# Latent attention: angles between projection slices, four heads first, the other keys inside the head loop

## What was changed

- `proj_rows` takes a function that is called after each slice. Through it the angles are computed on VectorE after slices 2, 3 and 4 of its loop, and the sine and the load of the root table stand on ScalarE after slice 5. Before, they stood behind the loop.
- The transposes of the latents are preceded by three filler products (`busy=(3, 0)`).
- `up` is split into products and moves, and `norms` into sums, roots and scaled keys. The sums and the root of the first key group stand earlier in the streams.
- The odd ones of the first nine jobs, and job 10, are emptied by VectorE.
- Only nine jobs stand ahead of the first scores. The second group's keys are scaled at step 1 of the head loop and transposed at step 2; the scores of head 4 stand at the end of step 3. One filler product stands at step 1.
- The two late slices of the next projection stand at steps 0 and 5, instead of both at step 1.

```diff
@@ -453,7 +453,7 @@
                     for s in range(npairs):
                         products(0, s)
 
-        def proj_rows(w, nk, width, k0=0, parts=None, b0=0, free=None, events=None, split=None, ahead=2):
+        def proj_rows(w, nk, width, k0=0, parts=None, b0=0, free=None, events=None, split=None, ahead=2, between=None):
 
 
             A0, AW = open_units(nk)
...
 
+            @block.vector
+            def _(dve):
+                for k in range(nk - 2 + ahead):
+                    lo_unit(dve, 0, k + 2, A0)
+                    if between:
+                        between(k, dve=dve)
+
             @block.scalar
             def _(act):
                 for k in range(nk - 2 + ahead):
                     hi_unit(act, 0, k + 2, AW, A0)
-
-            @block.vector
-            def _(dve):
-                for k in range(nk - 2 + ahead):
-                    lo_unit(dve, 0, k + 2, A0)
+                    if between:
+                        between(k, act=act)
...
-        def late_units():
+        def late_unit(j):
 
             A0, AW, nk = last_units
 
             @block.scalar
             def _(act):
-                for k in range(nk, nk + 2):
-                    hi_unit(act, 0, k, AW, A0)
+                hi_unit(act, 0, nk + j, AW, A0)
...
+
+            def angles_between(k, dve=None, act=None):
+                if dve and k == 2:
+                    dve.wait_ge(misc_loaded, 64)
+                    V(dve, dve.tensor_copy(small[:, 22:24], pos_i))
+                    for t in range(NT):
+                        V(dve, dve.tensor_scalar(ang[:, t * 32:t * 32 + 32], freq, small[:, 22 + t:23 + t], None, ALU.mult))
+                    V(dve, dve.tensor_scalar(turns, ang, 1.0 / (2 * math.pi), None, ALU.mult))
+                if dve and k == 3:
+                    V(dve, dve.tensor_scalar(turns, turns, 12582912.0, None, ALU.add))
+                    V(dve, dve.tensor_scalar(turns, turns, -12582912.0, None, ALU.add))
+                    c1 = 6.28125
+                    c2 = round((2 * math.pi - c1) * 2 ** 21) / 2 ** 21
+                    c3 = 2 * math.pi - c1 - c2
+                    for c in (c1, c2, c3):
+                        V(dve, dve.scalar_tensor_tensor(ang, turns, -c, ang, ALU.mult, ALU.add))
+                if dve and k == 4:
+                    V(dve, dve.tensor_scalar(ang, ang, 3.1415925, -3.1415925, ALU.min, ALU.max))
+                    V(dve, dve.tensor_copy(arg[:, 64:128], ang))
+                    V(dve, dve.scalar_tensor_tensor(ang, ang, -1.0, ang, ALU.mult, ALU.min))
+                    m["arg"] = done("dve", dve.tensor_scalar(arg[:, 0:64], ang, math.pi / 2, None, ALU.add))
+                if act and k == 5:
+                    act.wait_ge(dve_done, m["arg"])
+                    m["cs"] = done("act", act.activation(cs[:, :, :, :], arg.rearrange("p (a b c) -> p a b c", a=2, b=2), ACT.Sin))
+                    act.wait_ge(dve_done, eps_set[0])
+                    act.activation(junk[:, :], eps[:, 0:1], ACT.Sqrt)
+
+            proj_rows(a["odd_w_in"][0], KC, 704, parts=((0, QR), (QR, 704)), events=latent, split=counts["xp"] - KC,
+                      between=angles_between)
 
             @block.gpsimd
             def _(pool):
...
                                                                      None, ALU.mult))
             transpose_split(lambda t, k: cp[:, t, k * P:k * P + P],
                             lambda k: pc("q_a", k) if k < 3 else pc("kv_a", k - 3), nk=5,
-                            waits=[([(dve_done, m["diag", t])], []) for t in range(NT)], barrier=False,
+                            waits=[([(dve_done, m["diag", t])], []) for t in range(NT)], barrier=False, busy=(3, 0),
                             by=lambda t, k: diags[:, t, k // 3, :])
...
 
-            def up(b0, w, nk, width, k0, parts, targets, sq, name, g, **how):
-
-                ready = proj_rows(w, nk, width, k0=k0, parts=parts, b0=b0, free=m.get((name, g - 1)), **how)
+            ready = {}
+
+            def moves(b0, parts, targets, sq, name, g):
 
                 @block.scalar
                 def _(act):
-                    act.wait_ge(a_used, ready)
+                    act.wait_ge(a_used, ready[name, g])
                     if g == 0 and name == "kv":
                         act.wait_ge(pool_done, x_free[0])
                     for t in range(NT):
@@ -2270,13 +2271,21 @@
                             for dst, lo, hi in targets:
                                 m[name, g] = done("act", act.activation(dst[:, t, two, :], src[:, :, lo:hi], ACT.Copy))
 
-            def q_up(g, **how):
-                up(0, wq[:, g * 768:g * 768 + 768], 3, 768, 0, ((0, 384), (384, 768)),
-                   ((qn, 0, NOPE), (qr, NOPE, QK)), (sqq, QK), "q", g, **how)
-
-            def kv_up(g, **how):
-                up(4, wkv[:, g * D:g * D + D], 2, D, 3, ((0, HALF), (HALF, D)),
-                   ((kn, 0, NOPE), (vv, NOPE, 2 * NOPE)), (sqk, NOPE), "kv", g, **how)
+            q_parts, kv_parts = ((0, 384), (384, 768)), ((0, HALF), (HALF, D))
+
+            def q_products(g, **how):
+                ready["q", g] = proj_rows(wq[:, g * 768:g * 768 + 768], 3, 768, k0=0, parts=q_parts, b0=0,
+                                          free=m.get(("q", g - 1)), **how)
+
+            def q_moves(g):
+                moves(0, q_parts, ((qn, 0, NOPE), (qr, NOPE, QK)), (sqq, QK), "q", g)
+
+            def kv_products(g, **how):
+                ready["kv", g] = proj_rows(wkv[:, g * D:g * D + D], 2, D, k0=3, parts=kv_parts, b0=4,
+                                           free=m.get(("kv", g - 1)), **how)
+
+            def kv_moves(g):
+                moves(4, kv_parts, ((kn, 0, NOPE), (vv, NOPE, 2 * NOPE)), (sqk, NOPE), "kv", g)
 
             def q_rotary(g):
 
...
                     dve.wait_ge(act_done, m["q", g])
...
 
-            def norms(g):
-
-
-                four = slice(4 * g, 4 * g + 4)
+            def k_sums(g):
 
                 @block.vector
                 def _(dve):
...
+
+            def roots(g):
 
                 @block.scalar
                 def _(act):
                     z = stats[:, g, :, :, :].rearrange("p a b c -> p (a b c)")
                     act.wait_ge(dve_done, m["hs", g])
                     m["hr", g] = done("act", act.activation(z, z, ACT.Sqrt, scale=1.0 / QK, bias=eps[:, 0:1]))
+
+            def scaled_keys(g):
+                four = slice(4 * g, 4 * g + 4)
 
                 @block.vector
                 def _(dve):
...
 
             last_in = {}
 
+            def on_vector(n):
+                return n % 2 == 1 if n < 9 else n == 10
+
             def run_jobs():
 
-
                 todo = [(n, j) for n, j in enumerate(jobs) if n not in m]
-
-                @block.tensor
-                def _(pe):
-                    for n, (src, dst, gain, ready, b) in todo:
+                for n, (src, dst, gain, ready, b) in todo:
+
+                    @block.tensor
+                    def _(pe):
                         for which, count in ready:
                             pe.wait_ge(which, count)
                         if b in last_in:
-                            pe.wait_ge(act_done, last_in[b])
+                            pe.wait_ge(*last_in[b])
                         for e in range(2):
                             for t in range(NT):
                                 ins = pe.transpose(bank[b][:, e * T + t * P:e * T + t * P + P], src(t, e), ident[:, :])
                         m[n] = done("pe", ins)
-                        last_in[b] = chain["act"] + 1 + n - todo[0][0]
-
-                @block.scalar
-                def _(act):
-                    for n, (src, dst, gain, ready, b) in todo:
-                        act.wait_ge(pe_done, m[n])
-                        m["job", n] = done("act", act.activation(dst, bank[b][:, :].rearrange("p (a t) -> p a t", a=2), ACT.Copy,
-                                                                 scale=pc(gain) if gain else 1.0))
-
-            q_up(0, split=latents)
+                    view_of = bank[b][:, :].rearrange("p (a t) -> p a t", a=2)
+
+                    if on_vector(n):
+                        @block.vector
+                        def _(dve):
+                            dve.wait_ge(pe_done, m[n])
+                            m["job", n] = done("dve", dve.tensor_scalar(dst, view_of, pc(gain) if gain else 1.0, None, ALU.mult))
+                        last_in[b] = (dve_done, m["job", n])
+                    else:
+                        @block.scalar
+                        def _(act):
+                            act.wait_ge(pe_done, m[n])
+                            m["job", n] = done("act", act.activation(dst, view_of, ACT.Copy, scale=pc(gain) if gain else 1.0))
+                        last_in[b] = (act_done, m["job", n])
+
+            q_products(0, split=latents)
+            q_moves(0)
             q_rotary(0)
-            kv_up(0)
+            kv_products(0)
```

(59 more changed lines are left out.)

## What the kernel has to compute

```python
def _mla_mixer(h, cos, sin, w_in, q_a_norm, kv_a_norm, w_q_up, w_kv_up, q_norm, k_norm, w_out):
    p = h @ w_in                                          # 1024 -> 384 + 256 + 64
    c_q, c_kv, k_pe = jnp.split(p, (Q_RANK, Q_RANK + KV_RANK), axis=-1)
    q = (_rmsnorm(c_q, q_a_norm) @ w_q_up).reshape(B, T, 8, 192)
    kv = (_rmsnorm(c_kv, kv_a_norm) @ w_kv_up).reshape(B, T, 8, 256)
    k_nope, v = kv[..., :128], kv[..., 128:]
    k = jnp.concatenate([k_nope, jnp.broadcast_to(k_pe[:, :, None, :], (B, T, 8, 64))], axis=-1)
    q = _rmsnorm(q, q_norm)
    k = _rmsnorm(k, k_norm)
    q = jnp.concatenate([q[..., :128], _rope(q[..., 128:], cos, sin)], axis=-1)
    k = jnp.concatenate([k[..., :128], _rope(k[..., 128:], cos, sin)], axis=-1)
    o = _causal_attention(q, k, v)
    return o.reshape(B, T, 1024) @ w_out
```

## The kernel as it stood

| | |
|---|---|
| time, median of 3 runs | 2219.28 us (2214.47 to 2219.45) |
| the profiled execution | 2216.07 us, span 2214.0 us |
| mean granted TensorE clock | 0.984 |
| TensorE busy | 2132.6 us, 96% |
| VectorE busy | 1569.1 us, 71% |
| ScalarE busy | 1224.3 us, 55% |
| GpSimd busy | 192.4 us, 9% |
| chain of waits that ended last | TensorE 87%, VectorE 6%, ScalarE 5%, issue 1% |
| latent attention | about 776 to 904 us of the span |

### Its profile

How to read it: one execution, slowest core, us unless ns; L and a number is a source line. 1 busy time by engine, 2 the same in 40 slices (tenths; PEclk the granted TensorE clock), 3 DMA queues, 4 the chain that set the end, 5 groups by cost and what they waited for, 6 DMA issues and landing times.

```text
span 2214.0 us, 36961 instructions
## 1 busy us (share of the span) xinstructions
PE 2132.6 (96%) x13288; PEld 1815.1 (82%) x13288; DVE 1569.1 (71%) x2482; ACT 1224.3 (55%) x1738; POOL 192.4 (9%) x193
## 2 busy tenths in 40 slices
PE   9999999999999988999999998799999999999996
PEld 7888888888888885888888887578878888977885
DVE  6776696777777664677777765777778675878765
ACT  6555723655555465655565546855546554446552
POOL 2001051000000030000000010010002001421000
PEclk9999999999999997999999999999999999999998
DMA  8664513666566441677576634057647663545762
GB/s 252 181 192 124 151 51 96 187 180 192 154 196 191 136 132 39 190 225 238 153 216 180 184 100 150 12 180 209 197 144 218 185 192 107 153 133 172 218 187 69
DMA packets 474540, 358.07 MB, mean 162 GB/s; under 512 B 13792, under 2 KB 440105, under 8 KB 474452
## 3 DMA queue, kind: packets, MB, share of 16 engines
q1 hardware_dynamic: 470128, 344.83, 52.4%
q0 software_dynamic: 4064, 11.92, 1.7%
q10 hardware_dynamic: 260, 0.10, 0.0%
HBM read 355.73 MB, written 1.07 MB: 161 GB/s over the span
## 4 chain that ended last, share of the span: by engine, by line
PE 87%; DVE 6%; ACT 5%; issue 1%; DMA 0%; POOL 0%; SPq 0%; DVEq 0%; ACTq 0%; POOLq 0%
PE bank L948 30%; PE bank L974 21%; PE bank L950 15%; PE bank L493 5%; PE bank L443 4%; ACT arena L2772 1%; DVE lo_a L366 1%; PE bank L3108 1%; PE bank L3146 1%; PE bank L1182 1%; PE bank L600 1%; ACT hi_a L360 1%; DVE stat L755 1%; DVE x_res L575 1%; PE bank L3013 1%
## 5 line engine op out<-in xcount | busy, mean ns | idle before, releaser
L948 PE MATMUL bank<-act_split,hi_a 128*128 128x512 f32 x2816 | 1003.5, 399 | 6.1 <-DVE act_split L652 6.1
L950 PE MATMUL bank<-act_split,lo_a 128*128 128x256 f32 x2816 | 790.9, 281 | 0.0
L366 DVE TENSOR_TENSOR lo_a<-raw_a,hi_a 128x1024 fp32r<-128x1024 f32 x484 | 583.5, 1244 | 135.4 <-ACT hi_a L360 132.3
L948 PEld LDWEIGHTS bank<-act_split,hi_a 128*128 128x128 f32 x2816 | 529.8, 188 | 136.9 <-issue 7.6
L360 ACT ACTIVATE hi_a<-raw_a 128x1024 fp32r<-128x1024 f32 x484 | 495.7, 1055 | 116.3 <-PE bank L950 56.8
L950 PEld LDWEIGHTS bank<-act_split,lo_a 128*128 128x128 f32 x2816 | 532.4, 189 | 7.0 <-issue 0.7
L916 DVE TENSOR_REDUCE hf<-bank 128x256 f32<-128x512 f32 x176 | 121.5, 690 | 313.1 <-PE bank L950 313.1
L885 ACT ACTIVATE hi_b<-raw_b 128x1024 fp32r<-128x1024 f32 x176 | 186.4, 1059 | 200.9 <-PE bank L974 200.7
L974 PE MATMUL bank<-hi_b,h_hi 128*128 128x512 f32 x704 | 276.6, 393 | 0.4
L974 PE MATMUL bank<-lo_b,h_hi 128*128 128x512 f32 x704 | 275.9, 392 | 0.0
L974 PE MATMUL bank<-hi_b,h_lo 128*128 128x512 f32 x704 | 274.0, 389 | 0.0
(11 more groups left out here) (484 smaller groups left out, 2479.9 us busy)
## 6 DMA issues: line engine op xcount, KB each, us to landing
raw_a<-in_ffn_w_gate SPq DMA_DIRECT2D x176, 512.0 KB, 5.2
raw_a<-in_ffn_w_up SPq DMA_DIRECT2D x176, 512.0 KB, 6.2
raw_b<-in_ffn_w_down SPq DMA_DIRECT2D x176, 512.0 KB, 3.5
raw_a<-in_hgrn_w_in SPq DMA_DIRECT2D x32, 512.0 KB, 4.3
raw_a<-in_even_w_in SPq DMA_DIRECT2D x24, 512.0 KB, 4.8
raw_a<-in_nsa_w_in SPq DMA_DIRECT2D x16, 512.0 KB, 4.8
raw_a<-in_even_w_out SPq DMA_DIRECT2D x8, 512.0 KB, 4.0
raw_a<-in_odd_w_out SPq DMA_DIRECT2D x8, 512.0 KB, 4.2
```

The source lines that it names most:

```text
L366: dve.tensor_tensor(lo_a[:, slot, :], raw_a[:, slot, :], hi_a[:, slot, :].bitcast(F32), ALU.subtract).then_inc(a_lo_done, 1)
L948: pe.matmul(parts[:, :].rearrange("p (m t) -> p m t", m=2), hi_a[:, n % 4, w], act_split[:, :, k, :], start=(k == 0), stop=False)
L950: return pe.matmul(parts[:, 0:T], lo_a[:, n % 4, w], act_hi[:, k, :], start=False, stop=(k == KC - 1))
```

## Forecast, written ahead of the run

The prediction took TensorE to bound the kernel (96% of the span, 87% of the chain of waits). Its terms, 4.5 + 2.5 + 1 = 8 us off 2219.3, gave 2211 us, with 2206 to 2217 as the range.

## Timing with the edit

The edit hardly moved the run time (-0.25%).

| | before | after |
|---|---|---|
| median | 2219.28 us (2214.47 to 2219.99, 7 runs) | 2211.55 us (2209.22 to 2216.91, 7 runs) |
| ratio of after to before | | 0.9975, 95% interval 0.9964 to 0.9986 |
| profiled execution, its span | 2216.07 us, 2214.0 us | 2216.90 us, 2215.1 us |

A forecast was written before the change was run, and what follows sets the result against it.

The forecast's parts named there:

- TensorE's wait of 5.57 us: After the latent projection: angles, sine and table load move between the slices, so the query products begin 4 to 5 us sooner.
- Both engines have slack between the slices: In the latent projection: the angles, sine and 1.28 us table load fit between the slices, where both engines have slack.
- The scores begin about 5 us sooner from the key order and the split copies: Before the scores: half of the banks on VectorE and the second keys later make the scores begin about 5 us sooner.
- the second gap's gain: Before the scores: about 5 us sooner, partly given back by transposes, a filler and key scaling in the loop; net 2 to 3 us.
- the forecast term of +1 us: In the first heads: about 1 us more gained if the clock falls less there.
- the way to the other side: Among the first four heads: VectorE's added work delays weights and maxima; some 10 us of new waits make 2222 us; chance of slower 0.05.
- The sum of 8 us: Whole kernel: 4.5 from the first gap, 2.5 from the second and 1 from the clock, 8 us off 2219.3.

## Review

### Why the time came out as forecast while one step failed

The kernel gained 5.5 us (ratio 0.9975, 3.1 to 8.0 us), and the main cause is the first half of the change: with angles, sine and root table between the slices, the chain behind the latent projection is shorter. Alone it gave the same ratio of 0.9975. The second half, with the second keys moved into the head loop and the copies shared, gains when it stands alone (0.9986, with 0.9973 to 1.0000 as its interval, which overlaps that of the first); together with the first it gives its gain back, because TensorE runs the first heads at half clock. In the trace of the change 3.8 us are gained up to the query products and 5.8 us between the query transposes and the scores, and 7.0 us are lost in the head loop; the stage is 2.4 us shorter.

- *The angles, the sine and the table load leave TensorE's wait of 5.57 us, and the query products begin 4 to 5 us sooner.* The mechanism held, the size was a little too high. They begin 3.8 us sooner, counted from the start of the projection. With this half alone the kernel took 0.9975 of before (0.9962 to 0.9988), as much as the whole change. The transposes fell from 4.63 to 2.39 us. The wait is closed by the chain and not by the three filler products (products that nobody reads, there to keep TensorE busy): without them the ratio was 0.9970.
- *Both engines have slack between the slices.* Not quite: TensorE waited 0.71 us within the projection for a low part from VectorE, which it had not done before, and the projection took 16.6 instead of 15.7 us.
- *The scores begin about 5 us sooner from the key order and the split copies.* The size held: the stretch from the query transposes to the scores fell from 13.8 to 8.0 us. The runs give it to the key order: with the second keys put back ahead of the scores, and the copies still shared by two engines, that stretch was 14.0 us in the trace. The key sums cost 0.75 us of the gain in advance, since VectorE runs them ahead of a low part that TensorE waits for (1.30 us there, 0.55 before).
- *About 2.5 us of the second gap's gain remain, and 1 us more since the clock falls less in the first heads.* This is the step that failed. The head loop grew from 36.9 to 44.0 us, by 7.0 us, and from the query transposes to the output projection the kernel lost 1.3 us. The clock did not fall less: it stood at 0.50 from about 834.5 to 851.5 us, with TensorE busy nearly all the time, in both traces of the change, and its mean over the loop fell from 0.82 to 0.71. The length of the loop times what its mean clock lacks to 1 is 6.6 us before and 12.7 us after; that makes, as an estimate, 6.1 of the 7.0 us the clock's. So the forecast term of +1 us had the wrong sign and was several microseconds too small. The one filler product in the loop was priced at 0.9 us and took 1.7 us, at half clock. Alone, the second half did about what was forecast for it: 3.1 us by the ratio, and 5.2 us off the stage in its trace.
- *VectorE, with more to do among the heads, delays every weight and maximum.* This was the way to the other side, and not what happened. With the first half undone and the same instructions in the heads, the loop took 36.8 us. The waits of that kind are short: 1.31 us behind the second late slice, where before had 1.83 us behind the two together, and 0.97 us behind the first when the heads run at full clock.
- *The sum of 8 us.* The median fell by 7.7 us, the ratio says 5.5 us, the stage in the trace shrank by 2.4 us. The sum was too high by the failed step, and the range held the time. That the median came within 1 us of the forecast is luck in part: timed again beside the kernel before, the same program was 6.4 us faster by the medians.

That the clock is what the heads lose is shown from two sides. With five more filler products in the waits ahead of the scores, the loop took 38.6 us instead of 44.0 at a mean clock of 0.86, and the kernel 0.9953 of before (0.9934 to 0.9971) instead of 0.9975. With the first half undone, the clock was full at 837 us, the mean in the loop was 0.91 and the loop took 36.8 us. Alone, the halves shorten the stage by 3.6 and 5.2 us; together by 2.4 us, though 8.8 us would be their sum.

What stays open: why the clock stays down for 17 us with both halves and for some 3 us with the second alone, although TensorE's waits right ahead of the scores are the same 2.43 and 0.69 us. The fillers at the latents are not the reason, as the long stretch was there without them. The half clock that fell upon the latents before (0.83 from 795 to 815 us) is gone with the first half; whether the later stretch grows from that was not tried. Nor is it shown that the fillers ahead of the scores work by closing the waits, and not by moving the later work to another moment. The traces hold one or two executions of each kernel, and for the change the gain of the stage there (2.4 us) is below the interval of the ratio (3.1 to 8.0 us), so the unprofiled executions may have had less of the long stretch.

### What to carry to other kernels

When TensorE's work is brought forward behind a string of short waits, look at the granted clock of the stretch that follows as well as at the waits: here 9.3 us of earlier start became 2.2 us. Filler products in those waits, into banks that were already free, delayed the first scores by 0.2 us and shortened the head loop by 5.3 us; for the whole kernel that was 4.9 us by the ratios, with intervals that overlap. And time two halves of a change alone and together: here 3.6 and 5.2 us alone became 2.4 us together.

### What the runs showed of the hardware

- TensorE's clock fell to 0.50 behind waits of 2.43, 0.43 and 0.69 us with transposes between them, and stayed there while TensorE was busy without a pause from 835 to 849 us. Being busy did not bring it back at once.
- Behind the same wait of 2.43 us the stretch at half clock was about 3 us long with the first half undone, 10 us before and with the first half alone, 17 us in both traces of the change, and 24 us (about 830 to 854 us) with the second keys ahead of the scores.
- The same instructions ran the heads in 36.8 us in one kernel and in 44.0 us in another, and the two differ only in what stands some 40 us earlier in the program.
- In 12 runs on one chip one and the same program, that of the change, spread from 2207.93 to 2219.03 us, and the faster ones had by and large the higher mean clock: 0.988 at 2208.0 us, 0.983 at 2219.0 us.
- A load of one of ScalarE's function tables took 1.28 us, and the next ScalarE instruction began 1.30 us after the load did, as in the rows below. ScalarE: Activation LUTs of the Trainium skill ("What ACT_TABLE_LOAD costs") gives 1283 ns for the load, which agrees, and adds about 1380 ns of drain; the rows of this kernel show no such time between load and use.

```profile
788.05 1.28 ACT L2180 ACT_TABLE_LOAD   x1
789.35 0.20 ACT L2180 ACTIVATE junk<-eps 128x1 f32<-128x1 f32 x1
```
